# Low parts of split weights written over their own chunks, group tiles in 16 KB, and two chunks moved ahead of the last unit, in an eight-core transformer block

### What is the reference?

```python
proj = rms_norm(x, g_norm_mix) @ w_in
z, xbc, dt_raw, q, kv, att_g, mix_g = jnp.split(proj, SPLIT_POINTS, axis=-1)
xbc = silu(causal_dwconv(xbc, conv_w, conv_b))          # 4 taps
y = ssd_chunked(xs, dt, a, bm, cm) + d_skip * xs        # state-space branch, 8 groups
y_ssm = rms_norm(y * silu(z)) @ w_ssm_branch
o = gate0 * o_c + gate1 * o_s + gate2 * o_w             # compressed, selected, windowed attention
y_att = o @ w_attn_branch
x = x + (g_ssm * y_ssm + g_att * y_att) @ w_o
x = x + square(relu(rms_norm(x, g_norm_mlp) @ w_up)) @ w_down
return rms_norm(x, g_norm_final)
```

### What was edited?

The low part is written over the chunk itself (`raw_low` is the same place, typed as the low part), so the three `wlo` buffers are gone and `RING` has 17 places in place of 14. Every place, of a unit too, is now free only at `chunk_done`. The group tiles fit 16 KB: one `th` buffer in place of two, and the tanh of the gate goes into `tm` in place of `z_th`. The 4 KB from `region + 16 KB` on are a `MORE` place, in place of the one in the third `wlo` buffer. `LATE` is gone, since `mf` and `upc` now lie in its tile `fall`. `FREED` is 10. This gives 31 places up to the last unit and 41 after it. `SSM_AT` moves two more state-space chunks into step 7, ahead of its third unit. ACT copies the keys before it splits a chunk. In the tail `xo_copy` comes ahead of `cbt_copy`.

```diff
-SSM_AT = {(6, 0): (0, 2), (6, 1): (2, 4), (7, 0): (4, 6)}
-SSM_TAIL = 6
+SSM_AT = {(6, 0): (0, 2), (6, 1): (2, 4), (7, 0): (4, 8)}
+SSM_TAIL = 8
...
-RING, MORE, MID, LATE, FREED = 14, 4, 10, 1, 12
+RING, MORE, MID, FREED = 17, 4, 10, 10
...
-        wlo = [sb(f"wlo{i}", [P, 1024], F32R) for i in range(SPLITS)]
...
-        th = [sb(f"th{i}", [P, S]) for i in range(2)]
+        th = sb("th", [P, S])
...
-        more_at = [seg_at, split_at + 4 * D * 2, split_at + 4 * D * 5, region + 28 * D]
+        more_at = [seg_at, split_at + 4 * D * 2, region + 28 * D, region + 16 * D]
...
-        more_at += [fall_at]
-        more_at += [split_at + 4 * D * n for n in (0, 1, 3, 4)] + [h_at + 4 * D * n for n in range(8)]
+        more_at += [split_at + 4 * D * n for n in (0, 1)] + [h_at + 4 * D * n for n in range(8)]
...
+        raw_low = [sb(f"raw_low{n}", [P, 1024], F32R, offset=where)
+                   for n, where in enumerate([raw_at + 4 * D * n for n in range(RING)] + more_at)]
...
-            return whi[slot(n)], wlo[slot(n)]
+            return whi[slot(n)], raw_low[PLACES[UNITS[n]][0]]
...
-                elif before in SPLIT_NUMBER:
-
-                    sp.wait_ge(wlo_ready, SPLIT_NUMBER[before] + 1)
...
-            high(11)
             act.wait_ge(chunk_done, DONE[I_KTOK[3]])
             for t in range(NT):
                 A(ktok[:, t, :], bank[2 + t][:], ACT.Copy).then_inc(ktok_copied, 1)
+            high(11)
...
-                if 3 * g + n >= 2:
-                    act.wait_ge(silu_ready, 3 * g + n - 1)
-                A(th[(3 * g + n) % 2][:], grp[:, j, :], ACT.Tanh).then_inc(conv_tanh, 1)
+                if 3 * g + n:
+                    act.wait_ge(silu_ready, 3 * g + n)
+                A(th[:], grp[:, j, :], ACT.Tanh).then_inc(conv_tanh, 1)
...
-                    A(z_th[:], zs[:, half], ACT.Tanh, scale=0.5).then_inc(z_tanh, 1)
+                    A(tm[:, half], zs[:, half], ACT.Tanh, scale=0.5).then_inc(z_tanh, 1)
...
-            ssm_chunks(6, 7)
             cb(GROUPS - 1)
             x_turn(GROUPS - 1, 2)
-            ssm_chunks(7, 8)
+            ssm_chunks(8, 9)
             y_part(GROUPS - 1)
-            ssm_chunks(8, 10)
+            ssm_chunks(9, 11)
             y_sum(2)
-            ssm_chunks(10, 11)
+            ssm_chunks(11, 12)
             y_turn(2)
-            ssm_chunks(11, 15)
+            ssm_chunks(12, 15)
             mix_turn(0)
             ssm_chunks(15, 16)
```

More of the change, by code:

```diff
@@ L174, in places @@
         if n == DONE_LAST + RING + MORE + MID:
-            queue = [RING + MORE + MID + m for m in (*range(LATE, LATE + FREED), *range(LATE))] + queue
+            queue = [RING + MORE + MID + m for m in range(FREED)] + queue
         place = queue.pop(0)
@@ L280, in build @@
         h_own = sb("h_own", [P, KT, OWN])
+        raw_at = at[0]
         raw = [sb(f"raw{i}", [P, 1024]) for i in range(RING)]
@@ L364, in build @@
         near = sb("near", [P, 2, OWN])
-        z_th = sb("z_th", [P, QTR])
-        assert at[0] <= region + 20 * D, at[0] - region
+        assert at[0] <= region + 16 * D, at[0] - region
         at[0] = prob_at = region + 20 * D
@@ L381, in build @@
         hf = sb("hf", [P, KT, OWN])
-        mf = sb("mf", [P, KT, OWN])
-        upc = [sb(f"upc{i}", [P, QTR]) for i in range(2)]
-        assert at[0] <= prob_at, at[0] - prob_at
+        assert at[0] <= region + 16 * D, at[0] - region
+        mf = sb("mf", [P, KT, OWN], offset=fall_at)
+        upc = [sb(f"upc{i}", [P, QTR], offset=fall_at + 2 * D + D * i) for i in range(2)]
         g_final = sb("g_final", [P, 512], offset=w2_at)
-        more_at = [seg_at, split_at + 4 * D * 2, split_at + 4 * D * 5, region + 28 * D]
+        more_at = [seg_at, split_at + 4 * D * 2, region + 28 * D, region + 16 * D]
         more_at += [kv_at + 4 * D * n for n in range(5)] + [prob_at, prob_at + 4 * D, pcT_at, spent_at, done_at]
-        more_at += [fall_at]
-        more_at += [split_at + 4 * D * n for n in (0, 1, 3, 4)] + [h_at + 4 * D * n for n in range(8)]
-        assert len(more_at) == MORE + MID + LATE + FREED
+        more_at += [split_at + 4 * D * n for n in (0, 1)] + [h_at + 4 * D * n for n in range(8)]
+        assert len(more_at) == MORE + MID + FREED
         raw += [sb(f"raw{RING + n}", [P, 1024], offset=where) for n, where in enumerate(more_at)]
+        raw_low = [sb(f"raw_low{n}", [P, 1024], F32R, offset=where)
+                   for n, where in enumerate([raw_at + 4 * D * n for n in range(RING)] + more_at)]
         bank = [ctx.enter_context(nc.psum_tensor(f"bank{i}", [P, 512], F32)) for i in range(8)]
-        raw_loaded = [sem(f"raw_loaded{i}") for i in range(RING + MORE + MID + LATE + FREED)]
+        raw_loaded = [sem(f"raw_loaded{i}") for i in range(RING + MORE + MID + FREED)]
         whi_ready, wlo_ready, chunk_done = sem("whi_ready"), sem("wlo_ready"), sem("chunk_done")
@@ L519, in _ @@
                 if before is None:
-                    if place >= RING + MORE + MID + LATE:
+                    if place >= RING + MORE + MID:
                         sp.wait_ge(chunk_done, DONE_LAST)
-                    elif place >= RING + MORE + MID:
-                        sp.wait_ge(near_ready, 2 * GROUPS)
                     elif place >= RING + MORE:
@@ L848, in _ @@
                                       half_columns(a["g_final"].to_broadcast([OWN, D]), e)).then_inc(late_loaded, 16)
+            xo_copy(GROUPS - 1)
             cbt_copy(GROUPS - 1)
-            xo_copy(GROUPS - 1)
             own_tanh(GROUPS - 1)
@@ L1142, in silu @@
                 dve.wait_ge(conv_tanh, 3 * g + n + 1)
-                V.scalar_tensor_tensor(grp[:, j, :], th[(3 * g + n) % 2][:], 1.0, grp[:, j, :], ALU.add, ALU.mult).then_inc(silu_ready, 1)
+                V.scalar_tensor_tensor(grp[:, j, :], th[:], 1.0, grp[:, j, :], ALU.add, ALU.mult).then_inc(silu_ready, 1)
             def conv_c(g):
@@ L1295, in _ @@
                     dve.wait_ge(z_tanh, g // 2 + 1)
-                    step(V.scalar_tensor_tensor(zs[:, half], z_th[:], 1.0, zs[:, half], ALU.add, ALU.mult))
+                    step(V.scalar_tensor_tensor(zs[:, half], tm[:, half], 1.0, zs[:, half], ALU.add, ALU.mult))
                     step.wait()
```

### What does the profiler show before the change?

How to read it: one execution, slowest core, us unless ns; L and a number is a source line. 1 busy time by engine, 2 the same in 40 slices (tenths; PEclk the granted TensorE clock), 3 DMA queues, 4 the chain that set the end, 5 groups by cost and what they waited for, 6 DMA issues and landing times.

```text
span 470.5 us, 7477 instructions; the slowest of 8 cores (463.5 to 470.5 us)
## 1 busy us (share of the span) xinstructions
PE 452.9 (96%) x3014; PEld 334.1 (71%) x3014; DVE 247.5 (53%) x477; ACT 176.6 (38%) x314; POOL 10.7 (2%) x25
## 2 busy tenths in 40 slices
PE   9899999999999999999999999999999999999874
PEld 9777776889877777786777777777777755666432
DVE  0678772753478569477677574566665531110001
ACT  3844631555435445444454344334434310000001
POOL 0320000000000000000000000000000000000000
PEclk9999999999999999999999999999999999999999
DMA  7999635765753233233425499996774899999991
GB/s 228 289 240 330 247 110 203 230 186 167 213 190 130 95 135 134 91 136 134 163 74 180 132 312 313 338 316 208 246 253 148 269 321 345 335 321 315 347 329 41
DMA packets 30273, 103.41 MB, mean 220 GB/s; under 512 B 3408, under 2 KB 5232, under 8 KB 30240
## 3 DMA queue, kind: packets, MB, share of 16 engines
q1 hardware_dynamic: 28352, 101.45, 64.9%
q0 software_dynamic: 384, 0.78, 1.7%
q10 hardware_dynamic: 1504, 0.72, 0.6%
HBM read 102.67 MB, written 0.26 MB: 219 GB/s over the span
## 4 chain that ended last, share of the span: by engine, by line
PE 83%; DMA 11%; DVE 3%; ACT 2%; issue 1%; SPq 0%; DVEq 0%; ACTq 0%
PE bank L1407 22%; PE bank L1438 20%; PE bank L1410 10%; DMA raw<-in_weights 8%; PE bank L1462 6%; PE bank L1467 3%; DMA x_all<-in_x 2%; PE bank L1638 2%; PE bank L1667 2%; PE bank L1615 2%; PE bank L1478 2%; PE bank L1595 2%; PE bank L1655 2%; PE bank L1422 1%; PE bank L1418 1%; PE bank L1602 1%
## 5 line engine op out<-in xcount | busy, mean ns | idle before, releaser
L1407 PE MATMUL bank<-h_both,whi 128*128 128x512 f32 x448 | 109.6, 397 | 0.0
L1407 PEld LDWEIGHTS bank<-h_both,whi 128*128 128x128 f32 x448 | 82.2, 188 | 20.1 <-issue 2.3
L1132 DVE SCALAR_TENSOR_TENSOR grp<-bank,vec,grp 128x511 f32<-128x511 f32 (+2 forms) x72 | 53.8, 748 | 55.0 <-ACT grp L728 53.4
L896 DVE TENSOR_TENSOR wlo<-raw,whi 128x1024 fp32r<-128x1024 f32 x53 | 64.5, 1219 | 28.3 <-ACT whi L599 28.1
L599 ACT ACTIVATE whi<-raw 128x1024 fp32r<-128x1024 f32 x53 | 55.7, 1054 | 38.3 <-PE bank L1467 35.2
L1410 PE MATMUL bank<-h_both,wlo 128*128 128x512 f32 x224 | 55.3, 389 | 0.0
L1410 PEld LDWEIGHTS bank<-h_both,wlo 128*128 128x128 f32 x224 | 42.0, 188 | 8.7
L728 ACT ACTIVATE grp<-bank,vec 128x512 f32<-128x512 f32 x24 | 18.7, 778 | 68.1 <-issue 36.6
L1438 PE MATMUL bank<-raw,h_own 128*64 128x256 f32 x320 | 43.4, 392 | 0.0
L1438 PE MATMUL bank<-raw,uf 128*64 128x256 f32 x256 | 31.1, 385 | 6.6 <-DMA raw<-in_weights 6.6
L1462 PE MATMUL bank<-whi,h_both 128*128 128x512 f32 x128 | 31.8, 400 | 0.8 <-ACT ktok L683 0.8
(11 more groups left out here) (258 smaller groups left out, 540.7 us busy)
## 6 DMA issues: line engine op xcount, KB each, us to landing
raw<-in_weights SPq DMA_DIRECT2D x188, 512.0 KB, 9.7
x_all<-in_x SPq DMA_DIRECT2D x4, 512.0 KB, 8.4
raw<-in_weights SPq DMA_DIRECT2D x2, 256.0 KB, 17.8
cst<-in_consts POOLq DMA_DIRECT2D x1, 278.0 KB, 7.2
mask<-in_consts POOLq DMA_DIRECT2D x1, 256.0 KB, 8.3
g_final<-in_g_final ACTq DMA_DIRECT2D x2, 128.0 KB, 12.0
x_own<-in_x ACTq DMA_DIRECT2D x2, 128.0 KB, 6.8
w<-in_w POOLq DMA_DIRECT2D x1, 192.0 KB, 9.5
```

The costliest lines, as they stand in the source:

```text
L896: V.tensor_tensor(w_lo[:], arrival(UNITS[n])[0][:], w_hi[:].bitcast(F32), ALU.subtract).then_inc(wlo_ready, 1)
L1132: ins = V.scalar_tensor_tensor(grp[:, j, back:S], acc(p)[:, 0:S - back], vec[:, tap:tap + 1], grp[:, j, back:S], ALU.mult, ALU.add)
L1407: T.matmul(acc(p)[:], w_hi[:, k * P:(k + 1) * P], part[:, k, :], start=(k == 0 and n == 0), stop=False)
```

### How long did it take before?

| | before |
|---|---|
| median of 3 runs | 470.45 us (469.93 to 470.92) |
| the profiled execution's own time | 472.42 us |
| its span, slowest core | 470.5 us (cores from 463.5 to 470.5) |
| PE busy | 452.9 us, 96% |
| DVE busy | 247.5 us, 53% |
| ACT busy | 176.6 us, 38% |
| weight queue | 101.45 MB, 64.9% of 16 engines |
| granted TensorE clock | 0.999 on the slowest core |

### What happened to the run time?

Run time went down by 1.0%.

| | before | after |
|---|---|---|
| median | 470.62 us (4 runs, 469.93 to 470.92) | 465.50 us (4 runs, 465.29 to 465.88) |
| ratio | | 0.9898, 95% interval 0.9887 to 0.9910 |
| profiled execution | 472.42 us | 465.29 us |
| its span, slowest core | 470.5 us | 463.3 us |

The change makes the kernel 5.1 us faster by the medians (4.8 by the ratio); forecast were 6.1 us, and a range of 462.2 to 467.9 that holds the time. The spans differ by more, 7.2 us, because the profiled execution of the kernel before, at 472.42, was 1.5 us longer than the longest of its timed runs, while that of the kernel after is one of its timed runs.

The account below looks back on a forecast made before the run. The landing of the last weight loads was taken as the bound, not PE. Terms of -6.5, +1.8, -0.8 and -0.6 summed to -6.1 us, so a median of 464.3 us, range 462.2 to 467.9.

Parts of the forecast that it names:

- Places: Up to the last unit, 31 places for 28 leave 52 loads behind it, not 56: -6.5 us; -3.2 if two gained.
- Moved chunks: Two state-space chunks ahead of the third unit of step 7 make the last unit end later: +1.8 us.
- Keys: Before the values' product, copying keys ahead of ACT's split removes PE's 0.77 us wait: -0.8 us, bounds -0.8 to +1.2.
- State of the queue: At the last unit's end, the first freed load lands sooner, as the earlier burst is over: 0 to -1.1, taken -0.6 us.
- Pace: In the last product, weight loads land 1.62 us apart, where PE needs 0.88 us a chunk.
- Taking the difference from the profiled execution to the median: Whole kernel: the 6.1 us worked out against the profiled 472.42 us was taken from the median of 470.45 us.
- Less cover in the tail: Behind the last unit, PE waits 0.88 us before `cb` and 0.6 behind `y_turn`, hidden behind the loads.
- In place, one `th`, `tm`, `fall`, start of the ring: Splits, group tiles, `mf` and `upc`, first loads: writing in place, sharing buffers and three early ring places each cost 0.
- A: Loads ahead of the last unit's end: only two of four are gained, -2.9 us in all, 467.5 us; chance 0.13.
- D: Refills waiting for `chunk_done` eat the new places, so no change, 470.4 us; chance 0.04.
- C: At the end PE becomes the bound instead of the loads, 8.8 us less, 461.7 us; chance 0.08.
- B: Loads behind the last unit get slower: 468.5 us, or slower than before; chance 0.13, of it 0.04 on the slower side.

Follow-up runs that it names:

- one load more left: Kernel before with only the low part written over its chunk and the place free at `chunk_done`, low buffers unused, 57 loads left: ratio 1.0051.
- two fewer: Kernel before with only the two state-space chunks moved ahead of the third unit of step 7, 54 loads left in place of 56: ratio 0.9966.
- short loads: Changed kernel with the last 25 chunks but the very last loading only half of their columns: ratio 0.9809 to the kernel before.

### Why was the prediction right or wrong?

*What bounds the kernel:* right. The last landing did, not PE, in spite of PE's 96%. Four experiments show it clear of their intervals: one load more left (+2.4), two fewer (-1.6), three places withheld (+4.5) and short loads (-3.9).

*Places (-6.5):* right in the count, 52 for 56. Withholding three places cost 4.5 us where 3 x 1.62 = 4.9 were reckoned, so they were filled in time. The bound of "two gained" was too careful.

*Moved chunks (+1.8):* the state-space chunks ahead of the third unit took 361.55 - 357.94 = 3.6 us, where they took 360.59 - 358.71 = 1.9 before, so the two cost 1.7:

```profile
358.71 1.95 PE L1438 MATMUL bank<-raw,yf 128*64 128x256 f32 x16
360.59 3.93 PE L1407 MATMUL bank<-h_both,whi 128*128 128x512 f32 x16
```

The last unit ended 0.95 us later on core 2, and 0.9 as a mean of the eight cores, with 1.0 worked out for this and the keys.

*Keys (-0.8):* the wait is gone from the trace, and nothing behind the moved split made PE wait. Its worth in the time is not shown (0.4 us, inside the intervals).

*State of the queue (-0.6):* this is the step that failed. It said that after the change the first load freed at the last unit's end would find the queue emptier than before, and land nearer to 3.2 us than to 4.3. It took 5.2 us. The queue was no emptier: the single load issued at 367.3 landed 3.8 us later, at 371.1, 1.7 us behind the last unit's end, and the burst before had landed 1.6 us behind it too (370.1 against 368.48). The four loads that are now ahead of that end have to be moved in the stretch ahead of it, where the queue's share went from 0.69 with 220 GB/s to 0.82 with 275. That they are the reason is argued and not tested by itself, but the other traces agree. As a mean of the eight cores the first load freed took 4.90 us to land before and 5.25 after. On one chip it took 5.2 in the kernel without moved chunks and 5.6 to 5.9 in three with them, on another 4.9 with the low part in place only and 5.8 and 5.9 in two built on the changed kernel. So the term is +0.4 to +0.9, where -0.6 was taken. With it the sum is -6.5 + 1.8 - 0.8 + (0.4 to 0.9) = -5.1 to -4.6 us, where 5.1 and 4.8 were measured; the forecast of -6.1 lies outside the measured interval, -5.3 to -4.2.

*Pace:* the 1.62 us was read from the last stretch. On core 2, from the first landing behind the last unit to the last chunk that waits, the kernel before had (461.1 - 372.8) / 53 = 1.67 us and the kernel after (453.7 - 374.7) / 49 = 1.61. The prediction's check of its sum did not catch this, since it set the 56th landing beside the start of the 55th chunk; to the 54th it gives 368.51 + 4.3 + 53 x 1.62 = 458.7, and PE waited for that one until 461.1. So on core 2 the two profiles differ by +1.9 for the first landing, -6.7 for four loads and -2.6 for the pace, together -7.4, and the starts of the last waiting chunk differ by just that. The pace hid the failed term in the spans. The rate from 385 to 441 us is 331 GB/s in both, so it is not the rate that differed. The kernel takes a load as landed when all 16 DMA engines have counted up its semaphore (`then_inc(loaded, 16)`), and the trace has the time of each count. On core 2 before, the last came 1.6 us behind the first in the first load behind the last unit, and 5.6 us in the mean of ten loads up to the one that PE waited for last; after, 0.9 and 2.3. The lag grew by 4.0 us before and by 1.4 after, and the difference is the size of the 2.6 us. As a mean of the cores the pace was 1.63 before and 1.60 after. Nothing shows this as an effect of the change: in the other traces the lag varies from core to core, from 1.8 to 4.9 us.

*Taking the difference from the profiled execution to the median:* the two executions did not stand alike to their medians, +2.0 and -0.2 us. A difference of spans alone would have overstated the gain by 2 us. Why the profiled execution before was long is open, as no trace is there of its timed runs. On three of its cores, 0, 2 and 4, one engine lagged by 4.7 to 6.0 us at the end, more than on nearly all cores of the later traces; and it took what this kernel took on two other chips, 472.2 us, so it may have been taken on another chip, which the record does not say.

*Less cover in the tail:* both waits came, 0.92 for 0.88 and 0.52 for 0.6, the third went, and all stayed hidden behind the loads, as worked out: on every core PE still waits for loads behind them, and the moved chunks alone brought 1.6 us.

*In place, one `th`, `tm`, `fall`, start of the ring:* 0, as taken. The low parts take 1219 ns before and after. The others had no experiment of their own, but PE's waits other than on weight loads came to 5.4 us before and 5.5 after, as a mean of the cores.

*Rivals:* A fell with the places withheld, and the share of the queue from 360 to 370 us, which was to be near 1 for it, was 0.81 on core 2 (0.72 before). D fell with the result itself. PE did not become the bound (C), though its own bound was sized well, 9.0 for 8.8. The slower side of B didn't come: from 385 to 441 us the rate is 331 GB/s in both.

*What was to be seen:* the waits began at 450.3, near the 450 given, but there were three, not five or six.

### What carries over to other kernels?

Where PE is 96% busy, look whether its last waits all name loads. If they do, as here, the time follows from the number of loads left behind the point at which the queue becomes full, times the spacing of landings, and what matters is how many can be issued before it. A buffer freed ahead of that point was worth a load here, 4.5 us for three, and the same buffers given behind it brought nothing that could be measured. Moving consumption ahead of it gained a load for the price of its own work. Filling the stretch ahead of that point costs something too: the first load behind it then landed later here, so an "emptier queue" must not be counted as a gain on top. And a spacing read from one stretch of one profile can carry the growing lag of one DMA engine in it; check it from the first landing to the last wait, and on more than one core.

### What did the runs show of the hardware?

The cores of the kernel after differ by up to 3.5 us in span, and a good part of it arises in the first 20 us. After the change the four loads of `x` took up to 8.1 us to land on core 6 and up to 10.8 on core 7, and the first product of the weights began 2.1 us apart:

```profile
17.23 0.47 PE L1391 MATMUL bank<-h_both,whi 128*128 128x512 f32 x1 [0.27 <-DVE h_both L904]
...
19.31 0.47 PE L1391 MATMUL bank<-h_both,whi 128*128 128x512 f32 x1 [0.27 <-DVE h_both L904]
```

The first line is core 6, the second core 7; their spans ended at 459.8 and 462.8 us. On the three cores that began this product latest, at 18.5 us or later, the spans are 462.8 to 463.3 us, on the other five 459.8 to 462.2. So a late start is in the main carried to the end, and the metric takes the latest core.

From 385 to 441 us each of the eight cores got 330 to 334 GB/s at the same time, before and after, and yet one of the 16 engines of a core fell behind the others, by up to 6.0 us on core 4 of the kernel before. The time between landings was 1.66 us on that core and 1.67 on core 2 with its lag of 5.6 us, and 1.60 on cores 1 and 6 with lags of 2.5 and 2.2.
